# Five orders changed in an encoder layer, and the last two own tiles moved behind the first transposes

## The chip, the cores and the metric

One Trainium2 chip, all 8 of its cores, no exchange between them. Every core computes keys and values for the whole sequence and everything else for its own 256 of the 2048 rows. The metric is the device time in microseconds of the slowest core.

## The reference, cut to what matters

```python
u = rms_norm(x, norm_mix_g)                         # x: 2048 x 1024, float32
q, k, v, b, c, h = split(u @ w_in)                  # each 512 wide
s0, s1 = q0 @ k0.T + bias, q1 @ k1.T + bias         # 4 heads, two halves of 64 each
a = softmax(s0) - lam * softmax(s1)
att = rms_norm(a @ v, subln_g) * 0.8
conv = b * conv3_centred(c * h)                     # per channel, 3 taps over positions
x = x + concat(att, conv) @ w_out
z = rms_norm(x, norm_ffn_g)
x = x + (silu(z @ w_gate) * (z @ w_up)) @ w_down    # d_ff = 2816
return rms_norm(x, final_g)
```

## The kernel before, in words

Every float32 operand of a large product is split into a high part that TensorE takes as it is and a low part, the difference; a product is three passes (high by high, low by high, high by low). ScalarE (ACT) writes the high parts, VectorE (DVE) most low parts, GpSimd (POOL) some. Each engine runs one list of instructions written out by hand, in order; a wait on a semaphore holds up everything behind it on that engine. Almost all DMAs are issued by SyncE (SP), also in order.

**Start.** For each of 8 slices of the model width SP loads a slice of x, of w_k and of w_v (lines 295 to 300). ACT writes the three high parts and a square of x, DVE the low parts, POOL adds the squares. TensorE then runs `keys_kt` (12 matmuls) and `values_kt` (6 matmuls) of the slice. Three more blocks of 512 rows follow, with the values of the last two blocks after the keys.

**Own x.** While the last values run, ACT in `own_x_hi` and `own_squares` treats the core's own rows; POOL adds the four pairs of squares, and ACT's squares of pairs 2 and 3 wait for these additions. Between them ACT owes TensorE the read of each finished value tile (`v_hi`), since a value bank is used again two tiles later; DVE's `v_lo` reads it after that.

**Own tiles.** 16 tiles of w_own follow, 24 matmuls each (`own_tile`): 0 to 3 give the queries of a head, 4 to 15 the three kinds of the four convolution groups (kind 0 the gate c, kind 1 h, kind 2 b). Tiles 0 to 9 have a slot each, tiles 10 to 15 use slots 4 to 9 again, so the load of such a tile waits until the slot's earlier tile is done (`load_own`). From tile 8 on ACT writes a tile's high part and POOL its low part. After tiles 4 to 7 `double_q` stacks the queries twice; it needs the matrix `double` from ACT and, for its banks, that DVE has read query tile 3 (`keep_q`). For a tile of kind 1, DVE's `conv_tile` multiplies the bank by c and runs the three taps and a scale, four instructions on SBUF data; tile of kind 2 multiplies them by b and counts `conv_m`.

**Attention.** There are 8 units, head h and row half t: unit u is head u // 2, half u % 2. A unit's scores come in 4 pieces (half of the head, half of the keys) of 4 matmuls each. DVE's `add_bias` adds the bias window and takes the running minimum, ACT's `exponential` the exponentials with their sum, DVE's `recip` the reciprocal of the second sum, and POOL's `mix` combines both in two halves, each a scaling (line 504) and an addition (line 507). TensorE then transposes the result in 4 groups (`turn_group`), ACT and DVE split each group (`split_group`), and `mix_values` multiplies by v. The scores of units 0 and 1 stand between the own tiles (`SCORE_PIECES`), those of unit u + 2 within unit u. ACT's exponentials of units 0 and 1 stand in its own-tile loop, behind its `split_own` of that step.

**Projection.** In units 6 and 7, which have no scores left, TensorE runs the first four slices of w_out, for one half of the rows in each unit (`project`), then the rest with the last head's norm between (`head_means`, `spread_head`). ACT's `keep_o` of the last head, which `head_means` waits for, stands behind its split of the first gate and up weights; their load is issued once the last group of unit 7 is transposed.

**The rest.** 22 steps of gate and up (24 matmuls each), then the product with w_down, and the last norm.

Of the kernel before, what the change touches and what calls it, by code (L numbers as in the profile page):

```python
# [38 lines left out]
OWN_REUSED = (4, 5, 6, 7, 8, 9)  # L39
# [10 lines left out]
WARM_UPS = 16  # L50
HIGHEST = 3.0e38
# [9 lines left out]
SCORE_PIECES = {9: ((0, 0), (0, 1)), 10: ((0, 2),), 11: ((0, 3),), 12: ((1, 0), (1, 1)), 13: ((1, 2),), 14: ((1, 3),)}  # L61
# [13 lines left out]
def early_down(idx):  # L75

    first = 2 * (idx - (len(GU_ORDER) - EARLY_DOWN // 2))
    return range(first, first + 2) if first >= 0 else ()


def build(nc, x_blocks, x_own_t, x_own, norm_mix_g, w_k, w_v, w_own, lambda_q1, lambda_k1, lambda_q2, lambda_k2, subln_g,
# [5 lines left out]
    with ExitStack() as kept:  # L87
# [41 lines left out]
        def at(offset, name, shape, dt=FP32):  # L129
# [33 lines left out]
        OWN_AT = [8 * K * i for i in range(4)] + [X0 + 16512, X0 + 16512 + 8 * K] + [X1 + 8 * K * i for i in range(4)]  # L163
        wo_raw = [at(OWN_AT[i] + 4 * K, f"w_own_raw_{i}", [P, KT, P]) for i in range(OWN_SLOTS)]
        wo = [[at(OWN_AT[i] + 4 * K * n, f"w_own_{'hi' if n == 0 else 'lo'}_{i}", [P, KT, P], F32R) for n in range(2)]
              for i in range(OWN_SLOTS)]
# [119 lines left out]
        def _(sp):  # L286
# [114 lines left out]
            load_v(0, 1)  # L401
            load_window(2)
            sp.wait_ge(own_done, OWN_TILES)
# [51 lines left out]
        def _(pool):  # L455
# [59 lines left out]
            for n in range(OWN_LOADS, OWN_TILES):  # L515
# [25 lines left out]
        def _(act):  # L541
# [17 lines left out]
            def own_squares():  # L559
                for i in range(PAIRS):  # L560
# [15 lines left out]
            for kt in range(KT):  # L576
                act.wait_ge(first_loaded[kt], 32)
                nc.scalar.activation(x_part[0][0][:, kt], x_raw[0][:, kt], ACT.Copy, scale=gain[:, kt:kt + 1]).then_inc(x_hi_ready, 1)
                nc.scalar.activation(wk[0][:, kt], wk_raw[:, kt], ACT.Copy).then_inc(wk_hi_ready, 1)
                if kt >= 3:  # L580
                    act.wait_ge(first_added, kt - 2)
                into = acc[:, :] if kt == 0 else sq[:, kt % 2, 0]
                nc.scalar.activation(into, x_raw[0][:, kt], ACT.Square).then_inc(first_squared, 1)
                act.wait_ge(w_rows_loaded[kt], 16)
                nc.scalar.activation(wv[0][:, kt], wv_raw[:, kt], ACT.Copy).then_inc(wv_hi_ready, 1)
# [121 lines left out]

            for n in range(OWN_TILES):
# [122 lines left out]
        def _(dve):  # L831
# [16 lines left out]
            for kt in range(KT):  # L848
# [8 lines left out]
                dve.wait_ge(wv_hi_ready, kt + 1)  # L857
                nc.vector.tensor_tensor(wv[1][:, kt], wv_raw[:, kt], wv[0][:, kt].bitcast(FP32), ALU.subtract).then_inc(wv_lo_ready, 1)
# [146 lines left out]
            def conv_tile(n):  # L1005
# [7 lines left out]
                elif kind == 1:  # L1013
# [3 lines left out]
                    dve.sem_inc(conv_read, 1)  # L1017
                    nc.vector.tensor_scalar(conv_y[:, :], gated[:, own], taps[:, g, 1:2], None, ALU.mult).then_inc(conv_step, 1)
# [7 lines left out]
                else:  # L1026
                    dve.wait_ge(conv_step, steps + 5)
                    if g:
                        dve.wait_ge(conv_lo_ready, g)
                    nc.vector.tensor_tensor(conv_m[:, :], tile_bank(n)[:, own], conv_y[:, :], ALU.mult).then_inc(conv_read, 1)  # L1030
                    dve.wait_ge(conv_read, n - HEADS + 1)
                    dve.sem_inc(conv_m_ready, 1)
# [34 lines left out]
            for n in range(OWN_TILES):  # L1067
# [137 lines left out]
        def _(pe):  # L1205
# [89 lines left out]
            for kt in range(KT):  # L1295
# [7 lines left out]
                pe.wait_ge(wv_lo_ready, kt + 1)  # L1303
                for tt in range(2):
                    values_kt(0, tt, kt)
# [120 lines left out]
            for n in range(OWN_TILES):  # L1426
# [19 lines left out]
                if n == 9:  # L1446
# [5 lines left out]
            pe.wait_ge(conv_read, OWN_TILES - HEADS - 2)  # L1452
            for u in range(UNITS):
                h, t = divmod(u, TILES)
                ahead = u + 2 < UNITS
                turn_group(u, 0)
                turn_group(u, 1)
                if ahead:
                    score_piece(u + 2, 0)
                if t == 1 and h:  # L1460
                    head_means(h - 1)
                if ahead:
                    score_piece(u + 2, 1)
# [5 lines left out]
                if ahead:  # L1469
                    score_piece(u + 2, 2)  # L1470
# [3 lines left out]
                if ahead:  # L1474
                    score_piece(u + 2, 3)
                if t == 1 and h:
                    spread_head(h - 1)
                if u + 2 == UNITS:
                    pe.wait_ge(bias_added, 4 * UNITS)
                    pe.wait_ge(conv_lo_ready, CONV_GROUPS)  # L1480
                if not ahead:
                    project(t, 0, CONV_GROUPS)
                if t == 1:
                    mix_values(h, 1)
            mix_values(HEADS - 1, 2)
# [145 lines left out]
```

## Time and profile before

| | us |
|---|---|
| median of 3 runs (lowest to highest) | 575.68 (559.48 to 577.49) |
| the profiled execution | 558.81 |
| its span, slowest core | 557.0 |
| spans of the 8 cores | 547.5 to 557.0 |

| engine | busy us (share of the span) |
|---|---|
| TensorE, matmuls | 529.4 (95%) |
| VectorE | 314.4 (56%) |
| ScalarE | 253.6 (46%) |
| GpSimd | 146.2 (26%) |

The views show the slowest core, core 4. A span runs from the core's first instruction to its last; the time of the execution is somewhat longer. Matmuls are pipelined, so a matmul's own duration is longer than the distance to the next one, and busy shares of TensorE are those of a pipeline. L1331 is line 1331 of the kernel before.

### The profile page before, as it was taken

What the parts mean: (1) busy time and instruction counts of PE and PEld (TensorE: products, weight loads), DVE (VectorE), ACT (ScalarE), POOL (GpSimd) and SP (SyncE); (2) the same over time, 40 slices, a digit from 0 to 9 for tenths busy, and PEclk for the clock granted to TensorE, in tenths of its full rate; (3) what the DMA queues carried; (4) which work ended last, traced back from release to release, by engine and by line L of the source; (5) the groups of instructions that cost most, each with busy time, mean ns of one, the idle gap of its engine ahead of it and who ended that gap; (6) DMA issues with size and microseconds to landing.
All of it is one profiled execution on the core that took longest, in us unless ns stands there. A gap on an engine that the chain in (4) does not pass through costs nothing.

```text
span 557.0 us, 6842 instructions; the slowest of 8 cores (547.5 to 557.0 us)
## 1 busy us (share of the span) xinstructions
PE 529.4 (95%) x2677; PEld 441.2 (79%) x2677; DVE 314.4 (56%) x417; ACT 253.6 (46%) x366; POOL 146.2 (26%) x112
## 2 busy tenths in 40 slices
PE   7899999999999999998899989899999999999995
PEld 6787788887788798987688768688888888888884
DVE  2956806737134157687978865454655464468231
ACT  4755405544024525334686927444443534366211
POOL 1512501417000213537888880040000000000000
PEclk9899999999999999999999999899999999999999
DMA  8981833270539589697758477209744555476211
GB/s 169 255 232 38 258 162 97 78 278 1 152 109 278 218 251 327 206 283 222 243 148 305 133 232 287 104 9 327 307 152 151 182 228 194 152 264 189 77 38 38
DMA packets 42390, 102.66 MB, mean 184 GB/s; under 512 B 4020, under 2 KB 20404, under 8 KB 37684
## 3 DMA queue, kind: packets, MB, share of 16 engines
q1 hardware_dynamic: 42072, 101.72, 57.2%
q10 hardware_dynamic: 288, 0.52, 0.3%
q8 instruction: 21, 0.34, 0.3%
q14 instruction: 9, 0.07, 0.0%
HBM read 84.37 MB, written 17.86 MB: 184 GB/s over the span
## 4 chain that ended last, share of the span: by engine, by line
PE 65%; issue 8%; DVE 8%; DMA 7%; SPq 4%; ACT 4%; POOL 2%; POOLq 0%; DVEq 0%; ACTq 0%
PE banks L1511 22%; PE banks L1224 10%; PE banks L1216 8%; PE banks L1536 8%; PE banks L1331 6%; PE banks L1357 3%; PE banks L1382 2%; DMA k_stacked<-k_stacked 2%; DMA gate_up_raw<-in_w_gate_up 2%; PE banks L1407 2%; DMA xo_raw<-in_x_own_t 2%; DMA wk_raw<-in_w_k 1%; DVE w_out_lo L1059 1%; SPq L300 1%; PE banks L1368 1%
## 5 line engine op out<-in xcount | busy, mean ns | idle before, releaser
L1511 PE MATMUL banks<-gate_up_hi,z_t_hi 128*128 128x512 f32 x176 | 70.6, 401 | 0.7 <-DVE z_t_lo L1133 0.7
L1511 PE MATMUL banks<-gate_up_hi,z_t_lo 128*128 128x512 f32 x176 | 69.0, 392 | 0.0
L1511 PE MATMUL banks<-gate_up_lo,z_t_hi 128*128 128x512 f32 x176 | 68.8, 391 | 0.0
L1113 DVE TENSOR_TENSOR gate_up_lo<-gate_up_raw,gate_up_hi 128x2048 fp32r<-128x2048 f32 x21 | 48.1, 2292 | 34.6 <-ACT gate_up_hi L756 34.6
L839 DVE SCALAR_TENSOR_TENSOR x_lo<-x_raw,gain,x_hi 128x512 fp32r<-128x512 f32 x32 | 43.1, 1376 | 19.3 <-ACT sq L552 15.9
L1216 PE MATMUL banks<-x_hi,wk_hi 128*128 128x512 f32 x124 | 50.0, 403 | 3.6 <-DVE wk_lo L853 2.4
L1224 PE MATMUL banks<-wv_hi,x_hi 128*128 128x512 f32 x128 | 51.0, 398 | 0.6 <-DVE v_lo L909 0.6
L1216 PE MATMUL banks<-x_lo,wk_hi 128*128 128x512 f32 x128 | 50.8, 397 | 0.2 <-DVE x_lo L839 0.2
L1216 PE MATMUL banks<-x_hi,wk_lo 128*128 128x512 f32 x128 | 50.8, 397 | 0.0
L1224 PE MATMUL banks<-wv_lo,x_hi 128*128 128x512 f32 x128 | 50.2, 392 | 0.0
L1224 PE MATMUL banks<-wv_hi,x_lo 128*128 128x512 f32 x128 | 50.2, 392 | 0.0
L535 POOL TENSOR_TENSOR row_rstd<-row_mean,neg_half 128x1 f32<-128x1 f32 x4 | 2.2, 548 | 180.4 <-DVE row_mean L1197 177.8
L756 ACT ACTIVATE gate_up_hi<-gate_up_raw 128x2048 fp32r<-128x2048 f32 x22 | 42.1, 1913 | 11.8 <-DMA gate_up_raw<-in_w_gate_up 11.7
L507 POOL TENSOR_TENSOR exp<-exp,exp 128x1024 f32<-128x1024 f32 x16 | 39.3, 2456 | 1.3
L1511 PEld LDWEIGHTS banks<-gate_up_hi,z_t_hi 128*128 128x128 f32 x176 | 33.1, 188 | 7.5 <-issue 1.1
L1511 PEld LDWEIGHTS banks<-gate_up_hi,z_t_lo 128*128 128x128 f32 x176 | 33.1, 188 | 7.3
L1511 PEld LDWEIGHTS banks<-gate_up_lo,z_t_hi 128*128 128x128 f32 x176 | 33.1, 188 | 6.5
L1331 PE MATMUL banks<-xo_hi,w_own_hi 128*128 128x258 f32 x128 | 36.4, 284 | 0.0
L799 ACT ACTIVATE hid_t_hi<-banks 128x256 fp32r<-128x256 f32 x22 | 8.4, 383 | 61.0 <-PE banks L1520 61.0
L1331 PE MATMUL banks<-xo_lo,w_own_hi 128*128 128x258 f32 x128 | 36.1, 282 | 0.0
L1331 PE MATMUL banks<-xo_hi,w_own_lo 128*128 128x258 f32 x128 | 36.1, 282 | 0.0
L1536 PE MATMUL banks<-w_down_hi,hid_t_hi 128*128 128x512 f32 x88 | 34.7, 395 | 0.0
(169 smaller groups left out, 1221.5 us busy)
## 6 DMA issues: line engine op xcount, KB each, us to landing
gate_up_raw<-in_w_gate_up SPq DMA_DIRECT2D x22, 1024.0 KB, 7.1
w_down_raw<-in_w_down SPq DMA_DIRECT2D x22, 512.0 KB, 4.4
w_own_raw<-in_w_own SPq DMA_DIRECT2D x16, 512.0 KB, 8.0
k_stacked<-k_stacked SPq DMA_DIRECT2D x8, 1024.0 KB, 11.9
x_raw<-in_x_blocks SPq DMA_DIRECT2D x12, 512.0 KB, 8.3
window<-bias_vectors SPq DMA_DIRECT2D x4, 1088.0 KB, 11.8
k_stacked<-k_hi SPq DMA_DIRECT2D x8, 512.0 KB, 5.4
k_stacked<-k_lo SPq DMA_DIRECT2D x8, 512.0 KB, 7.1
```

What stands on the lines that cost most here:

```text
L507: nc.gpsimd.tensor_tensor(exp_0[u % 3][:, keys], exp_0[u % 3][:, keys], exp_1[u % 2][:, keys], ALU.add).then_inc(mixed_ready, 1)
L756: nc.scalar.activation(gu[c % 3][0][:, four], gu_raw[c % 3][:, four], ACT.Copy).then_inc(gu_hi_ready, 1)
L839: nc.vector.scalar_tensor_tensor(x_part[b % 2][1][:, kt], x_raw[b % 2][:, kt], gain[:, kt:kt + 1], x_part[b % 2][0][:, kt].bitcast(FP32), ...
L1113: nc.vector.tensor_tensor(gu[c % 3][1][:, four], gu_raw[c % 3][:, four], gu[c % 3][0][:, four].bitcast(FP32), ALU.subtract).then_inc(gu_lo ...
L1216: last = nc.tensor.matmul(k_bank[h], wk[w][:, kt, h * P:(h + 1) * P], x_part[b % 2][x][:, kt], start=(kt == 0 and n == 0), stop=(kt == KT ...
L1224: last = nc.tensor.matmul(v_bank[n % 2], x_part[b % 2][x][:, kt, tt * P:(tt + 1) * P], wv[w][:, kt], start=(kt == 0 and i == 0), stop=(kt ...
L1331: last = nc.tensor.matmul(bank[:, 0:HALO], wo[own_slot(n)][w][:, kt], xo[x][:, kt], start=(kt == 0 and i == 0), stop=(kt == KT - 1 and i = ...
L1357: last = nc.tensor.matmul(scores[piece % 2][:, b * BANK:(b + 1) * BANK], q_st[n][:, c, h, t * P:(t + 1) * P], k_st[h % 2][:, c, half * HAL ...
L1382: last = nc.tensor.matmul(o_bank[:, 0:OWN], v_head[v][:, kt], a_t[a][:, kt], start=(kt == 0 and n == 0), stop=(kt == KEY_TILES - 1 and n = ...
L1407: last = nc.tensor.matmul(banks[:, 2 * t + half], mixed[m][:, kt, t * P:(t + 1) * P], wp[kt][w][:, half * BANK:(half + 1) * BANK], start=( ...
L1511: last = nc.tensor.matmul(banks[:, idx % 4], z_t[z][:, kt, t * P:(t + 1) * P], gu[c % 3][w][:, kt], start=(kt == 0 and i == 0), stop=(kt = ...
L1536: last = nc.tensor.matmul(banks[:, y_banks[2 * t + half]], hid_t[h][:, f, t * P:(t + 1) * P], wd[slot][w][:, half * BANK:(half + 1) * BANK ...
```

## The change

- **Start.** The slices 0 and 1 of w_v are loaded after the slice 1 of w_k; ACT, DVE and TensorE treat the two after the keys of slice 1. From slice 2 on nothing differs.
- **Own squares.** ACT's squares of pairs 2 and 3 move behind the read of value tile (3, 1).
- **The doubling matrix** is written by ACT ahead of its own-tile loop, not in step 2 of it.
- **The taps.** `conv_tile` of kind 1 ends after the multiplication; the taps (`conv_taps`) come after the `add_bias` of the step.
- **The projection.** In units 6 and 7 the order of transposes, `mix_values` and `project` is written out; the first slices of w_out are run for both row halves one after the other.
- **Own tiles.** Scores, exponentials and `recip(0)` each move one own tile sooner. Own tiles 14 and 15 run behind the transposes of groups 0 and 1 of unit 0; DVE's work on them moves into unit 0. There is an eleventh slot, in the place of window 2, so tiles 10 to 15 use slots 10, 4, 6, 7, 5, 10; the load of window 2 moves behind the last own tile. ACT splits tile 14 in step 10 as before and tile 15 in step 13; POOL splits tile 15 after `mix(0)`.

```diff
-OWN_REUSED = (4, 5, 6, 7, 8, 9)
+OWN_REUSED = (10, 4, 6, 7, 5, 10)
+OWN_LATE = 14
+KEYS_AHEAD = 2
-SCORE_PIECES = {9: ((0, 0), (0, 1)), 10: ((0, 2),), 11: ((0, 3),), 12: ((1, 0), (1, 1)), 13: ((1, 2),), 14: ((1, 3),)}
+SCORE_PIECES = {8: ((0, 0), (0, 1)), 9: ((0, 2),), 10: ((0, 3),), 11: ((1, 0), (1, 1)), 12: ((1, 2),), 13: ((1, 3),)}
+def values_behind(kt):
+    return range(KEYS_AHEAD) if kt == KEYS_AHEAD - 1 else range(kt, kt + 1) if kt >= KEYS_AHEAD else ()
...
-                sp.dma_start(wv_raw[:, kt], w_v[:, kt]).then_inc(w_rows_loaded[kt], 16)
+                for ready in values_behind(kt):
+                    sp.dma_start(wv_raw[:, ready], w_v[:, ready]).then_inc(w_rows_loaded[ready], 16)
...
+            sp.wait_ge(own_done, OWN_TILES)
             load_window(2)
-            sp.wait_ge(own_done, OWN_TILES)
...
+            for n in range(OWN_LOADS, OWN_TILES - 1):
+                split_own(n)
...
                 mix(u)
+                if u == 0:
+                    split_own(OWN_TILES - 1)
...
-                    own_squares()
+                    own_squares((0, 1))
+                elif tt == 1:
+                    own_squares((2, 3))
...
+            set_double()
             for n in range(OWN_TILES):
...
-                elif OWN_SLOTS <= n + 4 < OWN_TILES:
+                elif OWN_SLOTS <= n + 4 < OWN_TILES - 1:
                     split_own(n + 4)
-                if n == 2:
-                    set_double()
+                elif n == 13:
+                    split_own(OWN_TILES - 1)
+                if n == 9:
+                    exponential(0, 0)
                 if n == 10:
-                    exponential(0, 0)
-                if n == 11:
                     exponential(0, 1)
-                if n == 13:
+                if n == 12:
                     exponential(1, 0)
...
-            for n in range(OWN_TILES):
+            for n in range(OWN_LATE):
...
+                if n >= HEADS:
+                    conv_taps(n)
...
-                if n == 12:
+                if n == 11:
                     recip(0)
...
                     split_group(u, g)
+                    if u == 0 and g < 2:
+                        conv_tile(OWN_LATE + g)
                     if g == 1 and u + 1 < UNITS:
                         recip(u + 1)
                     if u + 2 < UNITS:
                         add_bias(u + 2, g)
+                    if u == 0 and g == 0:
+                        conv_taps(OWN_LATE)
...
-            pe.wait_ge(conv_read, OWN_TILES - HEADS - 2)
-            for u in range(UNITS):
+            for n in range(OWN_LATE):
+                own_step(n)
+            pe.wait_ge(conv_read, OWN_LATE - HEADS)
+            for u in range(UNITS - 2):
                 turn_group(u, 0)
+                if u == 0:
+                    own_step(OWN_LATE)
                 turn_group(u, 1)
+                if u == 0:
+                    own_step(OWN_LATE + 1)
...
+            turn_group(UNITS - 2, 0)
+            turn_group(UNITS - 2, 1)
+            mix_values(HEADS - 2, 2)
+            mix_values(HEADS - 2, 3)
+            turn_group(UNITS - 2, 2)
+            turn_group(UNITS - 2, 3)
+            pe.wait_ge(bias_added, 4 * UNITS)
+            pe.wait_ge(conv_lo_ready, CONV_GROUPS)
+            project_both(0)
+            project_both(1)
+            turn_group(UNITS - 1, 0)
+            turn_group(UNITS - 1, 1)
+            project_both(2)
+            head_means(HEADS - 2)
+            mix_values(HEADS - 1, 0)
+            turn_group(UNITS - 1, 2)
+            turn_group(UNITS - 1, 3)
+            project(0, 3, 4)
+            spread_head(HEADS - 2)
+            project(1, 3, 4)
+            mix_values(HEADS - 1, 1)
             mix_values(HEADS - 1, 2)
             mix_values(HEADS - 1, 3)
```

## Rows read from the trace of the kernel before

**Rows 1.** The page's first line, core 4.
```profile
span 557.0 us, 6842 instructions; the slowest of 8 cores (547.5 to 557.0 us)
```

**Rows 2.** TensorE's waits: line, releaser: us in total, times, longest.
```profile
PE banks L1368 <- POOL exp L507: 2.6, 2, 1.4
...
PE banks L1390 <- ACT o_sq L691: 1.9, 1, 1.9
PE banks L1407 <- DVE w_out_lo L1059: 1.7, 1, 1.7
...
PE banks L1382 <- DVE a_t_lo L1002: 0.7, 1, 0.7
...
PE banks L1224 <- DVE v_lo L909: 0.6, 1, 0.6
```

**Rows 3.** Timeline, start: start us, us, engine, line, operation, count [idle before <-releaser].
```profile
10.02 0.63 ACT L585 ACTIVATE wv_hi<-wv_raw 128x512 fp32r<-128x512 f32 x1 [1.16 <-DMA wv_raw<-in_w_v]
...
11.36 0.72 ACT L578 ACTIVATE x_hi<-x_raw,gain 128x512 fp32r<-128x512 f32 x1 [0.71 <-DMA wk_raw<-in_w_k]
...
11.79 0.39 PE L1224 MATMUL banks<-wv_hi,x_hi 128*128 128x512 f32 x1
...
15.72 0.47 PE L1216 MATMUL banks<-x_hi,wk_hi 128*128 128x512 f32 x1 [2.41 <-DVE wk_lo L853]
```

**Rows 4.** Windows of 4 us: length, TensorE busy (matmuls), ...; granted clock third from last.
```profile
16.00:20.00 4.00, 4.00 (x12) 3.13 (x11) 2.69 (x4) 4.00 (x8) 1.49 (x2) 0.57 0.99 285
20.00:24.00 4.00, 4.00 (x19) 3.29 (x18) 4.00 (x5) 2.52 (x5) 2.22 (x2) 1.00 0.96 209
```

**Rows 5.** Timeline, 192 to 194 us, ACT.
```profile
192.92 0.64 ACT L566 ACTIVATE sq<-xo_raw 128x516 f32<-128x516 f32 x1 [1.07 <-POOL acc_own L473]
193.46 0.67 ACT L616 ACTIVATE v_hi<-banks,rstd_col 128x512 fp32r<-128x512 f32 x1
```

**Rows 6.** Timeline, 216 to 219 us, ACT, DVE and TensorE at the doubling.
```profile
216.55 0.68 ACT L665 ACTIVATE double<-identity 128x64 fp32r<-128x64 f32 x4
...
217.20 0.42 DVE L963 SCALAR_TENSOR_TENSOR q_scaled<-banks,rstd_own 128x256 f32<-128x256 f32 x1
...
217.72 0.70 PE L1345 MATMUL banks<-q_nat_hi,double 128*128 128x512 f32 x2 [1.18 <-ACT double L665]
```

**Rows 7.** Timeline, 244 to 271 us, all engines, at the first units.
```profile
244.67 1.01 DVE L1022 SCALAR_TENSOR_TENSOR conv_y<-gated,taps,conv_y 128x256 f32<-128x256 f32 x2
...
246.99 1.06 ACT L570 ACTIVATE w_own_hi<-w_own_raw 128x1024 fp32r<-128x1024 f32 x1 [7.60 <-DMA w_own_raw<-in_w_own]
247.96 2.00 ACT L676 ACTIVATE exp<-exp,neg_max 128x2048 f32<-128x2048 f32 x1
...
251.07 2.41 POOL L517 TENSOR_TENSOR w_own_lo<-w_own_raw,w_own_hi 128x1024 fp32r<-128x1024 f32 x1 [0.53 <-ACT w_own_hi L570]
...
253.89 1.21 POOL L504 TENSOR_SCALAR exp<-exp,recip,ratio 128x1024 f32<-128x1024 f32 x1
255.18 2.44 POOL L507 TENSOR_TENSOR exp<-exp,exp 128x1024 f32<-128x1024 f32 x1
...
257.81 3.84 DVE L1022 SCALAR_TENSOR_TENSOR conv_y<-gated,taps,conv_y 128x256 f32<-128x256 f32 x2
...
260.69 0.90 SPq L357 DMA_DIRECT2D k_stacked<-k_stacked  x2
...
262.04 1.27 DVE L989 CUSTOM_DVE_ANT_0 exp<-banks,window,half_min 128x1024 f32<-128x1024 f32 x1
...
263.80 0.69 DVE L1002 TENSOR_TENSOR a_t_lo<-banks,a_t_hi 128x512 fp32r<-128x512 f32 x1
...
270.19 0.66 PE L1368 MATMUL banks<-identity,exp 128*128 128x128 f32 x4 [1.44 <-POOL exp L507]
```

**Rows 8.** The chain of waits in order of time, 24 matmuls of one own tile.
```profile
253.13 2.88 PE banks L1331 x24
```

**Rows 9.** Timeline, 334 to 349 us, SP and ACT ahead of the last head's norm.
```profile
334.88 10.82 SPq L427 DMA_DIRECT2D gate_up_raw<-in_w_gate_up  x4
...
347.03 1.91 ACT L756 ACTIVATE gate_up_hi<-gate_up_raw 128x2048 fp32r<-128x2048 f32 x1 [0.53 <-DMA gate_up_raw<-in_w_gate_up]
```

More of the change, by code:

```diff
@@ L162, in build @@
         xo = [at(X0 + 8256 * n, f"xo_{'hi' if n == 0 else 'lo'}", [P, KT, HALO], F32R) for n in range(2)]
-        OWN_AT = [8 * K * i for i in range(4)] + [X0 + 16512, X0 + 16512 + 8 * K] + [X1 + 8 * K * i for i in range(4)]
-        wo_raw = [at(OWN_AT[i] + 4 * K, f"w_own_raw_{i}", [P, KT, P]) for i in range(OWN_SLOTS)]
+        OWN_AT = [8 * K * i for i in range(4)] + [X0 + 16512, X0 + 16512 + 8 * K] + [X1 + 8 * K * i for i in range(4)] + [STATS + 8704]
+        wo_raw = [at(OWN_AT[i] + 4 * K, f"w_own_raw_{i}", [P, KT, P]) for i in range(len(OWN_AT))]
         wo = [[at(OWN_AT[i] + 4 * K * n, f"w_own_{'hi' if n == 0 else 'lo'}_{i}", [P, KT, P], F32R) for n in range(2)]
-              for i in range(OWN_SLOTS)]
+              for i in range(len(OWN_AT))]
         acc_own = at(STATS + 8 * K, "acc_own", [P, HALO])
@@ L514, in _, with split_own @@
             pool.wait_ge(wo_lo_ready, OWN_LOADS)
-            for n in range(OWN_LOADS, OWN_TILES):
+            def split_own(n):
                 pool.wait_ge(wo_hi_ready, n + 1)
@@ L557, in own_x_hi, with own_squares @@
                     nc.scalar.activation(xo[0][:, kt], xo_raw[:, kt], ACT.Copy, scale=gain[:, kt:kt + 1]).then_inc(xo_hi_ready, 1)
-            def own_squares():
-                for i in range(PAIRS):
+            def own_squares(pairs):
+                for i in pairs:
                     n = PAIRS * (BLOCKS - 1) + i
@@ L583, in _ @@
                 nc.scalar.activation(into, x_raw[0][:, kt], ACT.Square).then_inc(first_squared, 1)
-                act.wait_ge(w_rows_loaded[kt], 16)
-                nc.scalar.activation(wv[0][:, kt], wv_raw[:, kt], ACT.Copy).then_inc(wv_hi_ready, 1)
+                for ready in values_behind(kt):
+                    act.wait_ge(w_rows_loaded[ready], 16)
+                    nc.scalar.activation(wv[0][:, ready], wv_raw[:, ready], ACT.Copy).then_inc(wv_hi_ready, 1)
             act.wait_ge(rel_loaded, 64)
@@ L856, in _ @@
                     x_lo(0, 0)
-                dve.wait_ge(wv_hi_ready, kt + 1)
-                nc.vector.tensor_tensor(wv[1][:, kt], wv_raw[:, kt], wv[0][:, kt].bitcast(FP32), ALU.subtract).then_inc(wv_lo_ready, 1)
+                for ready in values_behind(kt):
+                    dve.wait_ge(wv_hi_ready, ready + 1)
+                    nc.vector.tensor_tensor(wv[1][:, ready], wv_raw[:, ready], wv[0][:, ready].bitcast(FP32), ALU.subtract).then_inc(wv_lo_ready, 1)
             dve.wait_ge(rel_hi_ready, 1)
@@ L1017, in conv_tile, with conv_taps @@
                     dve.sem_inc(conv_read, 1)
+                else:
+                    dve.wait_ge(conv_step, steps + 5)
+                    if g:
+                        dve.wait_ge(conv_lo_ready, g)
+                    nc.vector.tensor_tensor(conv_m[:, :], tile_bank(n)[:, own], conv_y[:, :], ALU.mult).then_inc(conv_read, 1)
+                    dve.wait_ge(conv_read, n - HEADS + 1)
+                    dve.sem_inc(conv_m_ready, 1)
+            def conv_taps(n):
+                g, kind = divmod(n - HEADS, 3)
+                if kind == 1:
+                    steps = 5 * g
                     nc.vector.tensor_scalar(conv_y[:, :], gated[:, own], taps[:, g, 1:2], None, ALU.mult).then_inc(conv_step, 1)
@@ L1025, in conv_tile @@
                     nc.vector.tensor_tensor(conv_y[:, :], conv_y[:, :], rstd_own[:, own], ALU.mult).then_inc(conv_step, 1)
[L1026 to L1032, printed above, removed]
             def conv_lo(g):
@@ L1302, in _ @@
                     pe.wait_ge(x_lo_ready, KT)
-                pe.wait_ge(wv_lo_ready, kt + 1)
-                for tt in range(2):
-                    values_kt(0, tt, kt)
+                for ready in values_behind(kt):
+                    pe.wait_ge(wv_lo_ready, ready + 1)
+                    for tt in range(2):
+                        values_kt(0, tt, ready)
             keys_kt(0, KT - 1)
@@ L1425, in _, with own_step @@
             pe.wait_ge(xo_lo_ready, KT)
-            for n in range(OWN_TILES):
+            def own_step(n):
                 if n < 2:
@@ L1445, in _ @@
                     double_q(n - HEADS)
-                if n == 9:
+                if n == 8:
                     pe.wait_ge(q_kept, 8)
@@ L1468, in _ @@
                 turn_group(u, 2)
-                if ahead:
-                    score_piece(u + 2, 2)
+                score_piece(u + 2, 2)
                 if t == 0 and h:
@@ L1473, in _, with project_both @@
                 turn_group(u, 3)
-                if ahead:
-                    score_piece(u + 2, 3)
+                score_piece(u + 2, 3)
                 if t == 1 and h:
                     spread_head(h - 1)
[L1478 to L1482, printed above, removed]
                 if t == 1:
                     mix_values(h, 1)
+            def project_both(n):
+                project(0, n, n + 1)
+                project(1, n, n + 1)
+            turn_group(UNITS - 2, 0)
[19 more added lines that the diff above has]
+            mix_values(HEADS - 1, 1)
             mix_values(HEADS - 1, 2)
```

7 lines of the change are left out of this document (2 added, 5 removed).

## The prediction

> **What bounds the kernel now.** I read the page's first line, then TensorE's row, then TensorE's waits, then the timeline of each place that the diff touches. TensorE's matmuls are busy for 95% of a span of 557.0 us [rows 1]; so time is gained only where TensorE stands still, and lost wherever it newly does. The waits say how little there is: behind GpSimd's mixes 2.6 in two places, the last head's squares 1.9, the low part of w_out 1.7, a transposed group's low part 0.7, a value's low part 0.6 [rows 2]; and two that the timelines show, 2.41 at the keys of slice 1 [rows 3] and 1.18 at the doubling [rows 6]. Together 11.1 us, the most that the change could win if nothing else came late. The profiled execution took 558.81 us; the sum goes against that. It is 16.9 (3%) under the median of the runs shown and 0.7 under the lowest of them.
>
> **Start.** Before, the load of slice 0 of w_v has landed by 10.02, and slice 1 of x and w_k by 11.36 [rows 3]. With the two w_v slices behind, slice 1 comes some 1.3 sooner (the distance of these two rows, an estimate), and ACT and DVE drop one instruction each ahead of it. But the six value matmuls of slice 0 ran from 11.79 until 13.31 (15.72 less the wait of 2.41) [rows 3]: they filled 1.5 of the time in which TensorE now has nothing. So the keys of slice 1 start at about 14.4 in place of 15.72, and TensorE stands from 11.8 to 14.4, 2.6 us instead of 2.41. The 1.5 of value work, done later, eats the 1.3. What the row of clocks shows: behind the standstill of before, the granted clock was 0.57, near the 1.2 GHz level, with 12 matmuls in 4 us, and 1.00 with 19 in the next [rows 4]: seven matmuls, some 1.5 us. As long a standstill should leave the same. I take 0. Bounds: −1.5 if the clock stays up, +0.7 if slice 1 comes only half as much sooner.
>
> **Own squares.** ACT reads value tile (3, 1) at 193.46, behind a square that itself waited 1.07 for GpSimd [rows 5]. Two of the four squares go behind it: the read comes at least 1.7 sooner (0.64 and 1.07), more than TensorE's wait of 0.6 [rows 2]. Gain 0.5 (0 to 0.6); GpSimd's later sums feed a norm that is due only with the first queries.
>
> **The doubling matrix.** ACT finishes it at 216.55 + 0.68 = 217.23 and the wait is named after that; but q_scaled of tile 3, which the doubling waits for as well, ends at 217.20 + 0.42 = 217.62, and the matmul starts at 217.72 [rows 6]. The wait stays, with DVE as its name. Gain 0 (0 to 0.1).
>
> **Scores one tile sooner, own tiles 14 and 15 late.** Before, GpSimd's mix of unit 0 starts at 253.89, the first transposition of unit 1 at 270.19, after a wait of 1.44 for GpSimd [rows 7]. The new order asks for everything of this chain sooner, and one link does not move: the load of own tile 14. Its predecessors in SP's queue keep their order and waits (tile 13 still waits for own tile 7), so it lands at about 246.99, where ACT waited 7.60 for it [rows 7]. In ACT's list exponential (0, 1) stands behind that split. From these rows: split 246.99 to 248.0; exponential 2.00, so 250.1; `recip` 0.2, 250.3; first half of the mix 1.21 + 2.44 = 3.65 (GpSimd's split of tile 14, 2.41, runs beside the exponential), so 254.0: TensorE's first transposition of unit 0. It would be there about 1 sooner, so a new wait. The second half of the mix ends at 257.7, and only then does GpSimd split tile 15: 2.41, to 260.1. Own tile 15 starts there, behind a new wait for GpSimd: tile 14 (2.88, [rows 8]) and a transposition don't fill 254.0 to 260.1; TensorE stands for some 2. It ends at 263.0; the scores of unit 2 begin, 1.1 a piece, then on DVE `add_bias` 1.27, the four taps of tile 14 about 1.8 (two of them 1.01), a group's low part 0.69, `conv_tile(15)` about 0.4 [rows 7], then `recip(1)` 0.2: 268.5. Then 3.65 of GpSimd: 272.2 for the first transposition of unit 1, against 270.19.
>
> That is +2.0 without contention. The taps of tile 11 now come, on DVE, after the score work of their step and ahead of `recip(0)`, when GpSimd splits tile 14. What a row shows: a pair of taps beside GpSimd's mix took 3.84, and 1.01 without it [rows 7]. If this meets the split of 2.41, `recip(0)` is about 1.2 late (2.41 halved, as the overlap's place is not known), and everything behind it: +3.2. I take +2.6, midway, as both rows are this kernel's. In the Trainium skill, "SBUF — State Buffer", section "Who interferes with whom", a VectorE instruction with both inputs in SBUF and a GpSimd instruction that reads SBUF lock each other out, the later one blocking until the other is through; the 3.84 agrees. By that rule the middle would cost +3.2, without it +2.0.
>
> Lower bound: were neither the load nor GpSimd late, TensorE's own work would set unit 1, and the wait of 1.44 would go: −1.4. Upper bound +3.2. The transfers: window 2, which was issued ahead of v's end, now waits for own tile 15, and k of head 2 moves from 260.69 [rows 7] to about 265; it is first used a unit later, a unit being some 12.5 (257.6, the end of the first half mix of unit 0, to 270.19 [rows 7]), so hidden. Tile 15's load waits for own tile 10 and holds v's loads back some 5; v is read after unit 1's first groups, hidden.
>
> **Projection.** The rewritten order takes away the waits of unit 6 behind GpSimd (2.6 less 1.44, 1.2), for w_out 1.7 and for the low part 0.7 [rows 2]: 3.6. What is late next: `head_means` of the last head waits for ACT's squares, which stand behind ACT's splits of the first gate and up weights, the second at 347.03 + 1.91, their load issued at 334.88 after the last transposition [rows 9]. TensorE waited 1.9 there already [rows 2], so whatever it wins before, it waits for again, except as far as that load is issued sooner. The last transpositions come earlier by the 3.6 less the work now ahead of them (the third slice for both halves); I take 2.0 for the load's move, bounds −0.7 and −3.5 (near the full 3.6). The wait for the squares then grows to about 3.5.
>
> **Sum.** 0 − 0.5 + 0 + 2.6 − 2.0 = +0.1: 558.9, say **559 us**.
>
> **Rivals.** *A, the middle does not bind* (chance 0.2): tile 14 lands earlier, as tiles 10 and 11 wait less long for a slot, and the start keeps its clock: −1.5 − 0.5 − 1.4 − 2.0 = −5.4, 553.4. For it: every core drops waits; against it: ACT's 7.60 at 246.99. *B, GpSimd becomes the bound, on the slower side* (0.22): its two mixes, the split of tile 15 and the blocked `recip(0)` stand in one chain, so +3.2, and TensorE's standstills of some 2 and 1 there bring the clock of [rows 4] once more, 1.5 us: 0 − 0.5 + 3.2 + 1.5 − 0.7 = +3.5, 562.3. It decides once own tile 15 starts later than about 260 with the clock down. *C, all the named waits vanish* (0.06): 558.8 − 11.1 = 547.7; a still better start would make it 546. Each of the named waits has its order changed, which speaks for it, the load of gate and up against. *D, a load moved behind own tile 15 arrives late* (0.05): k of head 2 past its slack stops TensorE for the whole transfer, as exponentials, mixes and transposes follow one another; a standstill of one unit, 12.5, gives 571. *E, nothing of it reaches the end* (inside the forecast): 558.8.
>
> **Numbers.** The forecast, 559, has 0.47, its own range 556 to 561. The range to 8 in 10 takes in A and B with the bounds of the unknown costs: 552.5 to 564. About 2%, 11 us, is what a measurement of this kernel can tell from no change: only C's better half, with A at its far end, is faster by more (0.08), only D slower by more (0.06).
>
> **What would show it.** Start: the wait at the keys of slice 1 still about 2.5 and a granted clock near 0.57 after it. Squares: no wait for v_lo. Doubling: still about 1.2, now named after q_scaled. Middle: a wait before the first transposition of unit 0 and one of about 2 before own tile 15, both named after GpSimd; unit 1's first transposition near 272. Tail: no wait for w_out, the wait for the last squares at 3 or more. I am wrong if own tile 15 starts without a wait, if the load of tile 14 lands well before 247, or if the last head's squares come 3 us sooner.

## The result, and the profile after

The changed kernel took 564.83 us, median of 13 runs, beside 561.58 us of 13 runs of the kernel before. The ratio is 1.0059, 95% interval 1.0035 to 1.0083: some 3.3 us slower (0.0059 of 561.58), where +0.1 had been forecast. The time lies outside the range, which ended at 564, in part because the forecast was added to 558.81, an execution 2.8 us under the median of 561.58. Executions in which the cores of one die ran longer at a lower granted clock are left out of every ratio here, which leaves two of eight for e6 and two of six for e8 below, and the stages of e1 and e8, whose profiled execution was such a one, are not given.

The page's first line of the changed kernel (its slowest core is core 0):

```profile
span 561.5 us, 6841 instructions; the slowest of 8 cores (550.3 to 561.5 us)
```

TensorE's waits on that core (in total, times, longest), to be set beside [rows 2]:

```profile
PE banks L1387 <- DMA k_stacked<-k_stacked: 3.2, 1, 3.2
PE banks L1398 <- POOL exp L515: 2.7, 2, 2.2
PE banks L1245 <- DVE wk_lo L870: 2.7, 1, 2.7
PE banks L1398 <- DVE a_t_lo L1020: 2.3, 2, 1.3
PE banks L1420 <- ACT o_sq L707: 2.3, 1, 2.3
PE banks L1361 <- POOL w_own_lo L525: 2.2, 1, 2.2
...
PE banks L1387 <- DVE neg_max L1007: 1.2, 1, 1.2
PE banks L1375 <- issue: 1.2, 1, 1.2
```

Three rows of its windows, as in [rows 4], the granted clock third from last:

```profile
16.00:20.00 4.00, 4.00 (x12) 3.13 (x11) 4.00 (x4) 3.09 (x7) 2.90 (x2) 0.57 0.91 205
...
272.00:276.00 4.00, 2.67 (x7) 1.76 (x8) 4.00 (x7) 2.78 (x4) 3.92 (x3) 0.53 0.81 270
276.00:280.00 4.00, 4.00 (x16) 3.21 (x15) 2.82 (x5) 3.09 (x4) 3.38 (x4) 0.61 1.06 325
```

The waits for w_out, for v's low part and for unit 6's mix are gone from the list. In their place stand two for GpSimd in the middle, 2.2 us each, the second of a kind that [rows 2] does not have (w_own's low part, before own tile 15). And where TensorE had stood still, its clock was down: 0.57 behind the keys' wait, 0.53 just ahead of unit 1's start at 275.40 and 0.61 in the 4 us behind it.

The timeline of core 0 from 247 to 276 us holds the new chain, link by link:

```profile
247.18 1.06 ACT L583 ACTIVATE w_own_hi<-w_own_raw 128x1024 fp32r<-128x1024 f32 x1 [5.30 <-DMA w_own_raw<-in_w_own]
247.81 3.19 DVE L1052 SCALAR_TENSOR_TENSOR conv_y<-gated,taps,conv_y 128x256 f32<-128x256 f32 x2
248.15 1.99 ACT L692 ACTIVATE exp<-exp,neg_max 128x2048 f32<-128x2048 f32 x1
248.32 2.40 POOL L525 TENSOR_TENSOR w_own_lo<-w_own_raw,w_own_hi 128x1024 fp32r<-128x1024 f32 x1 [5.94 <-ACT w_own_hi L583]
251.39 0.15 DVE L1014 RECIPROCAL recip<-exp_sum 128x1 f32<-128x1 f32 x1
...
255.53 0.63 PE L1398 MATMUL banks<-identity,exp 128*128 128x128 f32 x4 [2.20 <-POOL exp L515]
...
259.18 2.35 POOL L525 TENSOR_TENSOR w_own_lo<-w_own_raw,w_own_hi 128x1024 fp32r<-128x1024 f32 x1
...
261.68 0.36 PE L1361 MATMUL banks<-xo_hi,w_own_hi 128*128 128x258 f32 x1 [2.21 <-POOL w_own_lo L525]
...
271.36 0.16 DVE L1014 RECIPROCAL recip<-exp_sum 128x1 f32<-128x1 f32 x1
...
275.40 0.90 PE L1398 MATMUL banks<-identity,exp 128*128 128x128 f32 x3 [0.49 <-POOL exp L515]
```

The load of tile 14 lands at 247.18, beside 246.99 in [rows 7]. The pair of taps took 3.19 in place of 1.01, and `recip(0)` stands behind it; unit 0's first transposition waits 2.20 and own tile 15 waits 2.21, both for GpSimd. Unit 1 starts at 275.40, where core 4 had it at 270.19 before [rows 7].

Below, stages are read off each core's timeline as the distance of two first matmuls, and averaged over the 8 cores: **start**, first keys to the keys of slice 3 (in brackets the cores on which the clock fell there, seen by more than 1 us of widened distances between matmuls); **middle**, the doubling to the first transposition of unit 1; **unit 1**, to that of unit 2; **unit 4**, to that of unit 5, the largest of the cores; **projection**, unit 6 to the first gate and up matmul. A kernel's stages come from one execution; e9, e10 and e13 have too few executions for a ratio.

| kernel | start | middle | unit 1 | unit 4, max | projection | ratio to before (95%) |
|---|---|---|---|---|---|---|
| before | 16.28 (4) | 52.02 | 9.01 | 10.81 | 42.74 | |
| changed | 16.58 (6) | 55.65 | 10.16 | 11.79 | 41.59 | 1.0059 (1.0035 to 1.0083) |
| e1 five orders | | | | | | 1.0014 (0.9983 to 1.0045) |
| e2 own tiles only | 16.06 (4) | 55.90 | 9.45 | 14.33 | 42.90 | 1.0057 (1.0021 to 1.0093) |
| e3 split 15 between | 17.93 (8) | 53.30 | 10.07 | 9.92 | 42.14 | 0.9998 (0.9972 to 1.0023) |
| e4 five, squares first | 18.01 (8) | 52.64 | 9.41 | 14.84 | 42.53 | 0.9979 (0.9943 to 1.0016) |
| e5 old start | 16.40 (4) | 55.53 | 9.90 | 14.49 | 41.45 | 1.0042 (1.0011 to 1.0072) |
| e6 middle reordered | 18.90 (8) | 49.26 | 10.04 | 12.12 | 42.39 | 0.9906 (0.9868 to 0.9944) |
| e7 k sooner | 16.31 (3) | 53.07 | 9.06 | 8.39 | 43.43 | 0.9990 (0.9960 to 1.0019) |
| e8 e5 + e6 + e7 | | | | | | 0.9886 (0.9846 to 0.9927) |
| e9 recip(0) first | 18.02 (7) | 60.70 | 10.16 | 14.20 | 41.89 | |
| e10 loads as before | 18.03 (7) | 55.71 | 10.18 | 9.49 | 41.89 | |
| e11 start filled | 16.06 (0) | 55.71 | 10.19 | 14.49 | 42.90 | 1.0050 (1.0020 to 1.0080) |
| e12 e8 + projection lists | 16.41 (4) | 49.43 | 10.04 | 8.99 | 40.45 | 0.9892 (0.9845 to 0.9939) |
| e13 exponential first | 17.46 (7) | 55.40 | 10.00 | 8.38 | 40.92 | |
| e14 e12 without e7 | 15.73 (2) | 49.44 | 10.03 | 14.00 | 40.46 | 0.9852 (0.9800 to 0.9905) |

### The profile page after: what moved, and what is told of

Read it like the earlier page. It is cut to its first block, busy times and chain, and to the rows that moved or that the text cites. A ratio compares the mean times of both kernels' runs of the same rounds, so it can differ in the third digit from the quotient of the medians.

```text
span 561.5 us, 6841 instructions; the slowest of 8 cores (550.3 to 561.5 us)
## 1 busy us (share of the span) xinstructions
PE 530.9 (95%) x2677; PEld 443.2 (79%) x2677; DVE 311.0 (55%) x417; ACT 252.9 (45%) x366; POOL 145.8 (26%) x112
## 4 chain that ended last, share of the span: by engine, by line
PE 76%; issue 6%; DMA 6%; DVE 5%; POOL 4%; ACT 2%; SPq 0%; POOLq 0%; DVEq 0%; ACTq 0%
PE banks L1564 22%; PE banks L1253 15%; PE banks L1245 11%; PE banks L1589 8%; PE banks L1361 7%; PE banks L1387 4%; PE banks L1437 3%; DMA k_stacked<-k_stacked 3%; PE banks L1412 2%; PE banks L1398 2%; DMA gate_up_raw<-in_w_gate_up 2%; DMA wk_raw<-in_w_k 1%; POOL exp L515 1%; POOL acc L481 1%; PE banks L1573 1%
```

## The experiments

**Which half costs: e1 and e2.** e1 is the changed kernel with the own tiles, scores and exponentials put back; e2 the reverse, the late own tiles without the five orders.

```diff
 # e1                                          # e2
-OWN_LATE = 14                                -KEYS_AHEAD = 2
+OWN_LATE = 16                                +KEYS_AHEAD = 1
 # with it slots, SCORE_PIECES, splits,        # with it squares, double, taps and the
 # exponentials and load_window as before      # projection's order as before
```

> The five orders alone: own tiles, scores and exponentials stand as before the change. Theory 'own tiles' (the late own tiles cost the time, the five orders win a little): from the keys of the last block to the first own tile 1.3 us shorter than before, from unit 6 to the first gate and up 0.5 us shorter at the median core, everything between as before; time 1 to 3 us under the kernel before, ratio 0.995 to 0.999. Rival 'orders' (the start and the rewritten projection cost the time): 2 to 4 us over the kernel before, ratio above 1.003.

> Own tiles 14 and 15 late and scores one tile sooner, without the five orders. Theory 'own tiles': from the doubling to unit 1 about 3.4 us longer than before, from unit 1 to unit 2 about 1.2 longer, projection and squares as before; time 4 to 6 us over the kernel before, ratio 1.007 to 1.011. Rival 'orders': within 1 us of the kernel before.

e2 behaves as the whole change does: middle 55.90, ratio 1.0057. So the late own tiles cost the time, although a little less than expected. The path differs, though. In e2 the taps still stand ahead of `add_bias`. On core 4 a pair of them takes 3.01 us beside one of GpSimd's splits, TensorE's scores wait 2.5 us behind that, and unit 0's first transposition comes 39.23 us after the doubling on the mean of the cores, where the changed kernel has it at 36.95. Own tile 15 waits 2.1 us for GpSimd all the same. So the taps meet a split of GpSimd's at either place, and their order moves this loss without taking it away. e1 bears out neither theory: at 1.0014, with an interval that reaches into both, the five orders show no gain and no clear loss. Two of them show a gain in the stages: from the last block's keys to the first own tile 65.29 us before and 64.16 changed, the projection 42.74 and 41.59. Something must take about that much back. e5 looks for it in the start.

**The start: e5, e10 and e11.** e5 takes the new start out of the changed kernel (KEYS_AHEAD = 1). e10 leaves ACT, VectorE and TensorE in the new order and puts back only the order of the loads. e11 leaves the new start and fills TensorE's standstill.

```diff
 # e10, SP
-                for ready in values_behind(kt):
-                    sp.dma_start(wv_raw[:, ready], w_v[:, ready])...
+                sp.dma_start(wv_raw[:, kt], w_v[:, kt])...
 # e11, TensorE
+                if kt == 1:
+                    for _ in range(14):
+                        nc.tensor.matmul(spread_bank[:, 0:P], identity[:, :], identity[:, :], start=True, stop=True)
                 if kt < KT - 1:
                     keys_kt(0, kt)
```

> The changed kernel with the start of before (each slice of w_v loaded and used right behind its slice of w_k). Theory 'start costs' (without the value matmuls of slice 0 TensorE stands still longer, and its clock stays at the lower level for longer): from the first keys to the keys of slice 3 about 1.5 us shorter than the three kernels with the new start (16.6 to 18.4 at the mean core), near the 16.2 of the two with the old one; time 1 to 2 us under the changed kernel, ratio to the kernel before 1.002 to 1.005. Rival 'start is neutral' (as predicted): the same stretch within 0.3 us, ratio 1.005 to 1.008.

> The changed kernel with the loads of the start issued in the old order, while ACT, VectorE and TensorE still treat w_v of slices 0 and 1 behind the keys of slice 1. It parts what the new start costs. Theory 'engine order' (TensorE has no value matmuls to fill its wait): from the first keys to the keys of slice 3 as with the whole new start, 17.5 to 18.5 at the mean core. Rival 'load order' (x and w_k of the next slices come no sooner, since all loads share the memory): near the old start, 16.2.

> The changed kernel with 14 matmuls on the identity (results not used) on TensorE between the keys of slice 0 and those of slice 1, 3 us of work at the full clock, where it otherwise stands still. Theory 'clock' (the standstill there costs by the lower clock behind it): the matmuls spaced for the 1.2 GHz level cost at most 0.5 us in the start, 1.5 to 2 on most cores of the changed kernel, and the keys of slice 3 start 1 to 1.5 us sooner. Rival 'data only' (the keys wait for w_k's low part and the clock matters little): the keys of slice 3 start no sooner than 25.5 to 26.5 us at the mean core, as with the new start.

The six kernels with the old start and stages in the table (before, e2, e5, e7, e12, e14) take 16.20 us there on average, the six with the new one (changed, e3, e4, e6, e9, e13) 17.82. The new start costs 1.6 in this stage. The clock fell on 21 of the 48 cores of the first six, on 44 of the 48 of the second. e10, in one execution, stays at 18.03, so it is the engines' order, not the loads'. With the standstill filled, the clock fell on no core, and the start took 16.06. The windows of e11's slowest core, to be set beside the row 16 to 20 of the changed kernel:

```profile
12.00:16.00 4.00, 3.98 (x32) 3.66 (x30) 2.33 (x2) 3.73 (x7) 1.83 (x1) 1.00 0.96 282
16.00:20.00 4.00, 3.75 (x17) 3.12 (x18) 4.00 (x6) 3.53 (x7) 2.33 (x2) 1.00 0.98 257
```

Seventeen matmuls at clock 1.00, in place of twelve at 0.57. The matmuls on the identity compute nothing that is used; what they keep up is the clock. So the clock is part of the price, as e11 was to test, but not all of it. The widened distances between matmuls add up to 1.09 us on the mean of the 48 cores with the old start and to 1.87 with the new one: the clock makes 0.8 of the 1.6. The other 0.8 is the new order itself: slice 1 comes 0.6 sooner, but 1.4 us of value work stand behind its keys now. On the whole kernel e5's 1.0042 lies where its theory put it and e11's 1.0050 too, but these runs cannot separate 1.6 us: both intervals overlap that of the changed kernel.

**The middle: e3, e6, e9 and e13.** Four reorderings of the lists around own tiles 14 and 15, which stay late in all of them.

```diff
 # e3, GpSimd: tile 15 between the halves of mix(0)
+                    if u == 0 and half == 0:
+                        split_own(OWN_TILES - 1)
 # e9, VectorE: recip(0) directly behind conv_tile(11)
+                if n == 11:
+                    recip(0)
                 if n in SCORE_PIECES:
 # e13: as e9, and ACT in step 10
+                if n == 10:
+                    exponential(0, 1)
                 if n < OWN_SLOTS - OWN_AHEAD:
 # e6: as e13; ACT splits tile 15 in step 12; VectorE's recip(1) ahead of add_bias(2, 0) and (2, 1); GpSimd
+            mix_half(0, 0)
+            for n in range(OWN_LATE, OWN_TILES):
+                split_own(n)
+            mix_half(0, 1)
```

> The changed kernel, but GpSimd splits own tile 15 between the two halves of unit 0's mix, not behind the second. Theory 'GpSimd's chain' (that split is what own tile 15 and everything behind it waits for): TensorE's wait of 2.2 us before own tile 15 goes, unit 1's first transposition comes 2.0 to 2.4 us sooner, time 2 us under the changed kernel. Rival 'VectorE's list' (the add_bias, the taps and the split ahead of the second reciprocal set unit 1): own tile 15 is sooner, unit 1 is not, time as the changed kernel.

> The changed kernel with its own tiles 14 and 15 still late, but the lists around them reordered: ACT runs exponential (0, 1) ahead of its split of tile 14 and splits tile 15 a step sooner; VectorE runs recip(0) ahead of the add_bias and taps of tile 11, and recip(1) ahead of the two add_bias of unit 2; GpSimd runs the first half of unit 0's mix ahead of both splits. Theory 'lists' (every loss in the middle is an engine's list that holds a link of the chain load, split, exponential, reciprocal, mix back): the waits of 2.0 before unit 0 and 2.2 before own tile 15 go or fall under 1, from the doubling to unit 1 at most 50.5 us (52.2 before, 55.9 changed), time 4 to 6 us under the changed kernel. Rival 'the tiles themselves' (two tiles within unit 0 delay the scores of unit 2 and so everything): the doubling to unit 1 stays over 53.

> The changed kernel, but VectorE runs recip(0) right behind the multiplication of tile 11, ahead of its two add_bias and its four taps. Theory 'contention' (the pair of taps takes 3.0 us beside GpSimd's split of tile 14 in place of 1.0, and recip(0) stands behind it): recip(0) no longer waits for the taps, but comes as soon as exponential (0, 1) is done only if VectorE's list does not stall for that; the exponential ends after the add_bias could have started, so VectorE stalls and unit 1's exponentials are later. TensorE's wait before unit 0 falls from 2.0 to under 1, unit 1 gains at most 1. Rival 'load' (the load of tile 14 alone sets unit 0): the wait stays at 2.0.

> The changed kernel with two of the moves of the reordered middle: ACT runs exponential (0, 1) ahead of its split of tile 14, and VectorE recip(0) ahead of the add_bias and taps of tile 11; GpSimd's list stays. Theory 'GpSimd's list binds next' (its split of tile 14, which waits for the load, stands ahead of unit 0's mix): the mix starts at most 1 us sooner, the wait before unit 0 falls from 2.0 to about 1.2, the one of 2.2 before own tile 15 stays, from the doubling to unit 1 54.5 to 55.2 us. Rival 'ACT's order was all': the wait before unit 0 goes, the doubling to unit 1 falls under 53.

e3 moves one instruction of GpSimd: the wait before own tile 15 goes and the middle is 2.35 us shorter. That is theory 'GpSimd's chain', to the size, and with 0.9998 the whole kernel is then level with the one before.

e9, in one execution, missed both of its expectations, by far: the middle grew by 5 us. VectorE's and TensorE's timeline of its slowest core:

```profile
249.70 0.16 DVE L1014 RECIPROCAL recip<-exp_sum 128x1 f32<-128x1 f32 x1 [5.92 <-ACT exp L692]
...
251.11 0.80 PE L1387 MATMUL banks<-k_stacked,q_stacked_hi 128*128 128x512 f32 x1 [3.06 <-DVE half_min L1007]
261.05 1.11 PE L1398 MATMUL banks<-identity,exp 128*128 128x128 f32 x4 [3.65 <-DVE c_own L1030]
```

VectorE waits 5.92 us at `recip(0)` for an exponential that ACT's list holds behind the split of tile 14, and that split waits for its load. Behind `recip(0)` stand two add_bias, so TensorE's scores stop too. The reciprocal was not the link to move; the exponential was. e13 moves that as well, and VectorE no longer stalls, but the middle stays at 55.40 (a shade over the 54.5 to 55.2 expected): GpSimd now has the split of tile 14, and with it the load, ahead of its mix. e6, with all three lists in step, takes the load out of the chain: 49.26, which is 6.4 under the changed kernel and 2.8 under the one before. ACT and TensorE of e6's slowest core:

```profile
244.44 2.01 ACT L699 ACTIVATE exp<-exp,neg_max 128x2048 f32<-128x2048 f32 x1 [0.55 <-DVE neg_max L1014]
...
250.18 1.06 ACT L590 ACTIVATE w_own_hi<-w_own_raw 128x1024 fp32r<-128x1024 f32 x1 [3.64 <-DMA w_own_raw<-in_w_own]
...
256.84 0.66 PE L1407 MATMUL banks<-identity,exp 128*128 128x128 f32 x4 [1.43 <-DVE c_own L1037]
```

The exponential now runs while ACT would wait for the load, and the wait for GpSimd is gone. One of 1.43 for VectorE stays before unit 0, so 'under 1' was missed there. e6 also moves the split of tile 15 and `recip(1)`; what each move brings by itself, beyond e3, e9 and e13, is not shown. The ratio, 0.9906, lies clear of 1 but rests on two executions; e12 and e14 below, with the same middle and five executions each, lie clear of 1 too. Late own tiles are a gain if the lists allow them.

**The projection: e4 and e12.** e4 is e1 with ACT's squares of the last head first; e12 has VectorE's mean first as well.

```diff
 # ACT (e4, e12, e14)
+            keep_o(HEADS - 1)
             split_gate_up(0, 0)
             split_gate_up(0, 1)
-            keep_o(HEADS - 1)
 # VectorE (e12, e14)
+            head_mean_of(HEADS - 1)
             split_gate_up(0, 0)
             split_gate_up(0, 1)
-            head_mean_of(HEADS - 1)
```

> The five orders alone, and ACT takes the last head's squares ahead of its splits of the first gate and up weights. Theory 'splits in front' (the wait for the squares comes from the two splits, 1.9 us each): TensorE's wait for o_sq, 2.3 us on every core of the changed kernel, goes to 0.7 at most, the gate and up start is 1.6 to 2.3 us sooner, ratio to the kernel before 0.991 to 0.996. Rival 'the gate and up weights bind anyway' (their splits, now later, hold the first gate and up matmuls): the wait moves to the first gate and up step, no gain over the five orders alone.

> Old start, reordered middle, sooner load of the last head's k, and in the projection both lists changed: ACT takes the last head's squares, and VectorE its mean, ahead of their splits of the first gate and up weights. Theory 'two lists' (with ACT's list alone changed the wait only moved to the transposition of head_rstd, 1.95 us, behind VectorE's splits, 4.5 us): the waits for o_sq and head_rstd both fall under 1 us and the first gate and up step starts 1.5 to 2.5 us sooner than with the three changes; ratio to the kernel before 0.983 to 0.988. Rival 'weights bind': the wait moves on to the first gate and up matmul, ratio 0.987 to 0.992.

In e4 the wait for the squares went, and the gain with it: its 0.9979 misses the 0.991 to 0.996 expected. Its 42.53 in the table is carried by the three cores whose clock fell there; the other five take 41.2, no less than the changed kernel's 40.7 to 41.9 on the seven cores whose clock stayed up. Core 0 of e4, VectorE and TensorE:

```profile
346.37 4.49 DVE L1134 TENSOR_TENSOR gate_up_lo<-gate_up_raw,gate_up_hi 128x2048 fp32r<-128x2048 f32 x2 [2.83 <-ACT gate_up_hi L769]
350.77 0.15 DVE L1061 SCALAR_TENSOR_TENSOR head_mean<-sum_sq,banks 128x2 f32<-128x2 f32 x1
...
351.75 0.43 PE L1418 MATMUL banks<-identity,head_rstd 128*128 128x128 f32 x2 [1.95 <-POOL head_rstd L519]
```

The head's mean stood behind the same weights on VectorE, for 4.49 us, and TensorE's 1.95 moved to the step that needs it: neither theory, a third list. In e12 both waits are under 0.2, and the projection takes 40.45 us on the mean of its cores, 1.1 under the changed kernel and 1.9 under e6, which shares its middle (1.5 to 2.5 less than e8 were expected, whose stage is not given). A wait of 1.2 for the low part of the mixed rows stands in it. On the whole kernel the gain is not shown: 0.9892 lies in the rival's range, not in the 0.983 to 0.988 of the theory, and level with e8's 0.9886. On all cores of e12 and e14 the stage is 40.44 to 40.48: the clock fell there on none.

**The load of k: e7, e8 and e14.** e7 is the kernel before with `load_k(3)` between the two parts of `load_v(1, ·)`. e8 joins e5, e6 and e7; e14 is e12 without e7.

> The kernel before with one change: the load of the last head's k is issued ahead of the second part of head 1's v, not behind it. Theory 'slowest core' (which core is slowest, and by how much, hangs on the wait for this load in unit 4: 0 on most cores, 1.2 to 2.4 us on three in the kernel before): from unit 4 to unit 5 is 8.4 us on all cores, time 1 to 2.5 us under the kernel before, ratio 0.9955 to 0.998. Rival 'it comes late elsewhere' (the transfers share what the memory gives): the wait moves to v of head 1 or w_out, time the same.

> The changed kernel with the old start, the reordered lists of the middle and the sooner load of the last head's k together. If all three theories hold their gains add up: 1.5, 4 to 6 and 1 to 2.5 us under the changed kernel, some 4 to 6 us under the kernel before, ratio 0.989 to 0.994. If the late own tiles or the shared memory bind: within 0.3% of the kernel before.

> The best version without the sooner load of the last head's k: old start, reordered middle, squares and mean of the last head ahead of the gate and up splits. Theory 'sooner k only moves the wait' (in the best version one core waited 4.7 us for v of head 1, whose load then stood behind k): that wait goes, waits for k of 1 to 3 us come back on some cores, ratio to the kernel before 0.984 to 0.990, no different from the best version. Rival 'sooner k gains': slower than the best version by 1 to 2 us.

In e7 the wait in unit 4 is gone on all cores, and the time is the same within its interval: 0.9990 (0.9960 to 1.0019). The wait can move, as the rival said: in e7 one core waits 1.6 us for v of head 1, in e12 three cores wait 1.6 to 4.7; in e14, where k is late again, the slowest core has the old one:

```profile
PE banks L1421 <- DMA v_head_lo<-v_split: 4.7, 1, 4.7
```

```profile
PE banks L1396 <- DMA k_stacked<-k_stacked: 3.9, 1, 3.9
```

The first is of TensorE's waits on e12's slowest core, the second of those on e14's. Which of the two orders is better these runs don't tell: 0.9892 and 0.9852, the intervals overlap. e14 beats both kernels, by 1.5% of the one before (1.0% to 2.0%); e8, with three of the parts, does so by 1.1%, from two executions.

## Why the prediction was wrong, step by step

Three steps of the sum failed: the start, set at 0, cost 1.6; GpSimd's hold on `recip(0)` came in full, where the forecast had taken half; and the lower clock in unit 1, which the sum had no term for, cost 1.1.

**Start: forecast 0, bounds −1.5 to +0.7; measured +1.6.** This step failed, outside its bounds. It had two errors. Slice 1 was to come 1.3 sooner; from the first keys to the keys of slice 1 the six old starts average 7.17 us and the six new ones 6.60, so 0.6 sooner, with 1.4 us of value work moved behind: 0.8 lost with no change of the clock. And "as long a standstill should leave the same" was read off core 4, where the clock fell already [rows 4]. Before, it fell on 4 of 8 cores. The standstill at the keys of slice 1 grew from 2.4 us on the mean of the old starts to 3.2 on that of the new, not to 2.6, and the clock fell on 44 of 48 cores in place of 21: another 0.8, which the sum had no term for.

**Squares: forecast −0.5; measured −1.1 on the mean, −0.4 on core 4** (64.80 to 64.41). The mechanism held. The size was core 4's, the smallest of the cores but two.

**Doubling: forecast 0 and a wait of 1.2; so it came out,** 4.20 us of stage before and after. Its label is "issue", not q_scaled as foretold.

**Middle: forecast +2.6, bounds −1.4 to +3.2; measured +3.4 on core 4** (52.47 to 55.87). Kernels with the own tiles of before range from 52.02 to 53.07 (before, e4, e7), those with the changed order from 55.53 to 55.90 (changed, e2, e5, e10, e11): +3.1 on their means, 55.70 less 52.58. Every link stood where the prediction had put it: the load at 247, both waits for GpSimd, the one before own tile 15 at 2.2. The size that was off is the contention. The prediction's bound had `recip(0)` 1.2 late and its forecast took half of that; the taps took 2.2 longer on core 0 (3.19 for 1.01), and `recip(0)` ran at 251.39 where its exponential was through at about 250.3, so 1.1 late: the bound of +3.2 nearly in full. By the Trainium skill, "SBUF — State Buffer", "Who interferes with whom", the later of two such instructions blocks until the other is done; the trace agrees, as the taps ended at 251.00, 0.28 behind GpSimd's split (248.32 + 2.40).

**After unit 1: no term; measured +1.1.** Behind the standstills of the middle the clock fell, 0.53 and 0.61 on core 0. Rival B had this term and the forecast did not. In unit 1 the mean granted clock was 0.77 to 0.85 on all 8 cores, with no wait of TensorE in it; in unit 0 it was 0.84 to 0.99, so a part of the price lies within the middle. In e6, e12 and e14 unit 1 also takes 10.0, but with the clock at 1.00: there it is a wait of 1.5 for a transposed group's low part.

**Projection: forecast −2.0, bounds −0.7 to −3.5; measured −1.15 on the mean, −4.25 on core 4** (45.90 to 41.65). The three waits went, 3.5 us, and the one for the squares came, as said; it is 1.4 to 2.6 on the 8 cores, not 3.5. With it came one of 1.05 in unit 6, for a transposed group's low part, which the sum did not have. But core 4 was the one core of the kernel before that had lost its clock there and waited for the squares most. A sum made on the slowest core takes its accidents for the kernel's.

**The sum.** Over the means of the cores the profile's stages give: first keys +1.27 (7.64 to 8.91), start +0.30, squares −1.13, middle +3.63, unit 1 +1.15, projection −1.15, in all +4.1, of which the mean span shows +4.2 (551.46 to 555.67). The first two terms differ from profile to profile; over the six kernels with either start they come to +0.3 and +1.6. Rival B's +3.5 is near the measured 3.3, and its mechanism, GpSimd's chain in the middle with the clock down behind it, is what e3, e6 and the windows show. It is not the whole: it had no start term either (1.6 too little), and its squares and its projection were too small a gain (by some 0.6 and 0.5). That its sum came so near is in part luck. Rivals C and D did not come about; k of head 2 was in time on all cores. The likeliest case was given 0.47 because the losses that a list can add were set at the middle of their bounds, on one core.

## What to carry to other kernels

Moving work into a gap is worth what the lists allow: follow each moved instruction to the slowest thing ahead of it on its own engine, here a load that ACT and GpSimd waited for, and move the links of a chain together. The reciprocal alone lost 5 us, the split of tile 15 alone gained 2.4, the lists moved together gained 6.4. Make the sum on every core's stages, not on the slowest core's alone, and price each new standstill of TensorE with the clock behind it.

## What the runs showed of the hardware

With the new start TensorE stood still for 3.2 us on the mean at the keys of slice 1, and on 44 of 48 cores the clock fell in this stretch, near to the 1.2 GHz level (0.57 in 4 us on the changed kernel's slowest core). The widened distances between matmuls add up to some 2.0 us on a core where it fell, to 0.3 to 0.6 on the others. Fourteen matmuls without use in place of the standstill kept it up on all 8.

A load issued by each of the 8 cores at the same place of the list lands some us apart. In the twelve kernels above with stages and the late load of the last head's k, 62 of 96 cores did not wait for it, the others up to 4.3 us; where the clock fell behind the wait, unit 4 grew by up to 6.5 us. In six of the twelve the core with the longest such unit was the slowest core.
